# Cumulated forget terms from rounded part and rest, and value products issued alternately for two column halves

## What was changed

The spread log-sigmoids become two fp32r tiles, the rounded part and the rest, and the triangle gets an fp32r copy. For each head, two f32 products over 256 columns become two fp32r products over 256 columns (the first block's positions act on all columns) and two over 128 (the second block's positions act on its own columns alone). VectorE makes the rounded part, the rest and two spreads in place of one. In `weigh` the loops are exchanged, so that neighbouring products go to the two halves of TensorE's columns (`par`) in turn.

```diff
-        lsb = early(0, [TB, NH, P])
+        def early_rounded(part, n):
+            at = place[part] - part * KC * HALF
+            early(part, [n])
+            return rounded[RING + part][:, at:at + n]
+
+        lsb = [early_rounded(i, TB * NH * P).rearrange("p (n k) -> p n k", k=P) for i in range(2)]
+        tri_r = early_rounded(1, T)
+        ls_part = early_rounded(1, 2 * TB * NH).rearrange("p (i n) -> p i n", i=2)
@@ GpSimd, among the constants
+            pool.tensor_copy(tri_r[:, :], tri[:, P:P + T])
@@ TensorE
             for hh in range(NH):
                 h = 2 * (hh % 2) + hh // 2
-                pe.matmul(o[:, hh, :], lsb[:, 0, h, :], tri[:, P:P + T], start=True, stop=False)
-                pe.matmul(o[:, hh, :], lsb[:, 1, h, :], tri[:, 0:T], start=False, stop=True)
+                for i in range(2):
+                    pe.matmul(o[:, hh, :], lsb[i][:, h, :], tri_r[:, :], start=(i == 0), stop=False)
+                for i in range(2):
+                    pe.matmul(o[:, hh, P:T], lsb[i][:, NH + h, :], tri_r[:, 0:P], start=False, stop=(i == 1))
@@ TensorE, weigh
-                for hh in range(NH):
-                    par, j = hh // 2, hh % 2
+                for j in range(2):
                     for kc in range(b + 1):
-                        last = pe.matmul(bank[DH * par:DH * par + DH, 7, j * T + b * P:j * T + (b + 1) * P],
-                                         value(kc, 2 * j + par), probT[:, kc, hh * P:(hh + 1) * P],
-                                         start=(kc == 0), stop=(kc == b))
+                        for par in range(2):
+                            hh = 2 * par + j
+                            last = pe.matmul(bank[DH * par:DH * par + DH, 7, j * T + b * P:j * T + (b + 1) * P],
+                                             value(kc, 2 * j + par), probT[:, kc, hh * P:(hh + 1) * P],
+                                             start=(kc == 0), stop=(kc == b))
@@ VectorE
-            dve.tensor_copy(lsb[:, :, :, :], fs[:, 5].unsqueeze(3).broadcast_to([P, TB, NH, P]))\
-                .then_inc(s_lsb, 1)
+            fs5 = fs[:, 5].rearrange("p t h -> p (t h)")
+            link(dve.tensor_copy(ls_part[:, 0], fs5))
+            link(dve.tensor_tensor(ls_part[:, 1], fs5, ls_part[:, 0], ALU.subtract))
+            for i in range(2):
+                last = dve.tensor_copy(lsb[i], ls_part[:, i].unsqueeze(2).broadcast_to([P, TB * NH, P]))
+            last.then_inc(s_lsb, 1)
```

## The program it belongs to

```python
c = jnp.cumsum(jax.nn.log_sigmoid(f_logit), axis=1)           # (B,S,H): the forget terms
s = einsum('bqhd,bkhd->bhqk', qi, k) * scale
s = s + ci.transpose(0, 2, 1)[..., None] - c_k[:, :, None, :]
s = where(kpos[None, :] <= qpos[:, None], s, NEG_INF)
p = softmax(s)
out = einsum('bhqk,bkhd->bqhd', p, v)                         # the value products, both attentions
```

## Where the time went without the edit

| | before |
|---|---|
| time, median of 3 (lowest to highest) | 467.13 us (467.06 to 467.44) |
| span of the profiled execution | 465.4 us |
| TensorE matmul busy | 446.0 us (96%) |
| VectorE / ScalarE / GpSimd busy | 252.4 (54%) / 172.6 (37%) / 60.4 us (13%) |
| DMA moved | 140.96 MB |

### Its profile

How to read it: one execution, slowest core, us unless ns; L and a number is a source line. 1 busy time by engine, 2 the same in 40 slices (tenths; PEclk the granted TensorE clock), 3 DMA queues, 4 the chain that set the end, 5 groups by cost and what they waited for, 6 DMA issues and landing times.

```text
span 465.4 us, 7043 instructions
## 1 busy us (share of the span) xinstructions
PE 446.0 (96%) x2813; PEld 309.0 (66%) x2813; DVE 252.4 (54%) x528; ACT 172.6 (37%) x276; POOL 60.4 (13%) x67
## 2 busy tenths in 40 slices
PE   6999999999999999999999999999999999998790
PEld 5889999999999999988874434443444434442230
DVE  5069959989986776996791313231421413231147
ACT  4076475445475777253652101111132101111035
POOL 8974920000000000000014300000000000000000
PEclk9999999999999999999999999999999999999997
DMA  7993544533555544999959999999999999999952
GB/s 245 302 331 118 182 143 145 183 128 129 180 182 182 182 175 154 403 420 346 367 214 363 394 423 421 421 421 422 420 420 421 422 420 422 421 422 420 421 239 90
DMA packets 39215, 140.96 MB, mean 303 GB/s; under 512 B 6744, under 2 KB 10993, under 8 KB 26896
## 3 DMA queue, kind: packets, MB, share of 16 engines
q1 hardware_dynamic: 37856, 138.72, 76.6%
q10 hardware_dynamic: 752, 1.58, 1.0%
q0 software_dynamic: 576, 0.23, 0.3%
HBM read 139.47 MB, written 1.05 MB: 302 GB/s over the span
## 4 chain that ended last, share of the span: by engine, by line
PE 79%; SPq 9%; DMA 8%; DVE 1%; ACT 1%; issue 0%; DVEq 0%; ACTq 0%
PE bank L1129 20%; PE bank L1414 16%; SPq L469 9%; PE bank L1438 8%; PE bank L1039 6%; DMA ring<-in_expert_w_down_dram 6%; PE bank L1269 5%; PE bank L1010 4%; PE bank L1258 4%; PE bank L1344 2%; PE bank L1354 2%; DMA ring<-in_w_in_dram 2%; PE bank L971 2%; PE bank L1250 1%; PE bank L1052 1%; PE bank L1064 1%
## 5 line engine op out<-in xcount | busy, mean ns | idle before, releaser
L1414 PE MATMUL bank<-ring,gates 128*64 128x512 f32 x512 | 113.5, 594 | 3.7 <-DMA ring<-in_expert_w_up_dram 2.6
L1129 PE MATMUL bank<-rounded 128*128 128x256 f32 x768 | 95.0, 284 | 0.0
L1129 PEld LDWEIGHTS bank<-rounded 128*128 128x128 f32 x768 | 92.8, 192 | 0.8 <-issue 0.7
L1414 PEld LDWEIGHTS bank<-ring,gates 128*64 128x64 f32 x512 | 35.9, 137 | 72.7 <-issue 66.8
L1438 PE MATMUL bank<-ring,gates 128*64 128x512 f32 x256 | 57.8, 597 | 0.1
L1583 DVE TENSOR_TENSOR rounded<-ring,rounded 128x1024 fp32r<-128x1024 f32 x32 | 37.0, 1219 | 9.3 <-ACT rounded L724 9.3
L1438 PEld LDWEIGHTS bank<-ring,gates 128*64 128x64 f32 x256 | 17.2, 136 | 33.6 <-issue 29.9
L2012 DVE TENSOR_TENSOR rounded<-bank,rounded 128x512 fp32r<-128x512 f32 x16 | 11.1, 692 | 45.5 <-ACT rounded L939 36.4
L724 ACT ACTIVATE rounded<-ring 128x1024 fp32r<-128x1024 f32 x32 | 31.2, 1056 | 4.2 <-PE bank L1039 4.1
L2000 DVE SCALAR_TENSOR_TENSOR gates<-gates,bank 128x512 f32<-128x512 f32 x8 | 6.0, 747 | 48.7 <-PE bank L1414 48.7
L1039 PE MATMUL bank<-rounded 128*128 128x256 f32 x240 | 29.6, 284 | 0.0
(11 more groups left out here) (286 smaller groups left out, 596.8 us busy)
## 6 DMA issues: line engine op xcount, KB each, us to landing
ring<-in_expert_w_gate_dram SPq DMA_DIRECT2D x32, 1024.0 KB, 17.9
ring<-in_expert_w_up_dram SPq DMA_DIRECT2D x32, 1024.0 KB, 18.3
ring<-in_expert_w_down_dram SPq DMA_DIRECT2D x32, 1024.0 KB, 19.8
ring<-in_w_in_dram SPq DMA_DIRECT2D x10, 2048.0 KB, 7.8
ring<-in_w_branch_dram SPq DMA_DIRECT2D x2, 2048.0 KB, 7.9
ring<-in_w_out_dram SPq DMA_DIRECT2D x2, 2048.0 KB, 10.4
ring<-in_w_in_dram SPq DMA_DIRECT2D x3, 1024.0 KB, 15.7
ring<-in_w_in_dram SPq DMA_DIRECT2D x1, 1280.0 KB, 9.5
```

The source lines that it names most:

```text
L1129: last = pe.matmul(bank[:, b, c * T:(c + 1) * T], w[wpart][:, k, at:at + P], hT_part[hpart][:, k, :], start=(k == 0 and hpart == wpart), s ...
L1414: done = pe.matmul(bank[CAP * e:CAP * e + CAP, part % 2, :], xg[:, FC * h + k, c:c + CAP], w[:, e, k * HALF:(k + 1) * HALF], start=(h == 0 ...
```

## On the chip

New time over old: 1.0033, so close to no change.

| | before | after |
|---|---|---|
| time, median of 19 runs (lowest to highest) | 467.07 us (466.09 to 469.03) | 468.90 us (467.05 to 470.56) |
| ratio, 95% interval | | 1.0033 (1.0021 to 1.0046) |
| span of the profiled execution (its time) | 465.4 us (467.06) | 468.8 us (470.56) |

The kernel became 0.3% slower; a gain of 0.7% was forecast. The profiled execution after is the longest of its 19, so its lines show the loss at its largest; a second one (469.26 us) is shown with the experiments. Runs of one kernel here scatter by 1.5 to 5 us, in part because in some executions the granted clock also falls in the first projection (to 0.54 at 12 to 14 us in one that was profiled).

A forecast was written before the change was run, and what follows sets the result against it. TensorE was taken to bound the kernel where the change acts, with expert loads behind it depending on it too. Savings of 1.7 + 1.6 = 3.3 us, less a few tenths for waits, gave 464.0 us, range 462.8 to 465.9.

The forecast's parts named there:

- time saved on TensorE ahead of the experts moves the end by as much: TensorE before 240 us: time saved there should move the whole stream of expert loads, and the end, by the same amount.
- The forget terms save 1.7 us: Forget products on TensorE: eight f32 products, 3.44 us, become rounded ones, saving 0.9 to 2.0 us, likeliest 1.7.
- The value products save 1.6 us: Four groups of value products on TensorE: 4.2 us become 2.6 at 0.055 us per 128-column instruction, saving about 1.6 us.
- The added VectorE work makes the first maximum slip by 1 to 2 us: VectorE before the second scores: maximum, ready at 60.0 us, slips 1 to 2; scores needing it move from 63.9 to 62.2.
- The sum: Whole kernel: 1.7 + 1.6 = 3.3 us saved, less a few tenths for waits that come into view.
- The strongest way to the other side: VectorE additions slow beside GpSimd, first maximum at 66 us, TensorE waits nearly 4 us: about 468.5 us; slower given 0.04.

## Afterwards

### Why the prediction was wrong

The main cause of the measured loss: VectorE's added work, 0.9 us, put two more of its operations on the indexer's scores beside GpSimd's subtractions, where each takes 2.5 us in place of 0.5; the first softmax maximum came at 65.4 us in place of 60.0, and TensorE, which had come early to the scores behind it, waited 2.2 to 3.1 us and then ran some microseconds at 1.2 GHz, which cost 1.6 to 3.0 more. With GpSimd held back until those operations were done, and all else as after the change, the kernel took 465.75 us against 468.83; with the rest and its spread left out on VectorE, so that the forget terms are inexact, and the same TensorE instructions, 464.56.

- **That time saved on TensorE ahead of the experts moves the end by as much: right, and it holds for lost time too.** Between the profiled executions of before (467.06 us) and after (470.56 us) the gate projections began 81.17 - 76.71 = 4.5 us later, the value products gave back 2 x (1.51 - 1.02) = 1.0, and the span grew by 468.8 - 465.4 = 3.4 us.
- **The forget terms save 1.7 us: right.** From the first forget product to the value projection it was 51.50 - 47.28 = 4.22 us before and is 2.62 us with the new products, 1.6 less. A rounded product takes about 0.15 us over 256 columns (0.29 for a pair) and 0.085 over 128 (0.17 for a pair); the estimate was 0.12 and 0.06 to 0.2.
- **The value products save 1.6 us: mis-sized.** The two groups of eight gave 1.0 us, the two groups of four nothing (0.59 us before and after). The price came from long products in the experts, 0.055 us per 128 columns; in a group of eight it is 1.02 / 16 = 0.064, in one of four 0.59 / 8 = 0.074. Why the groups of four gain nothing was not tried. With the exchanged loops alone the kernel took 465.91 us, before 467.12.
- **The added VectorE work makes the first maximum slip by 1 to 2 us, within the 3.9 us of room before TensorE needs it: the step that failed.** The maximum slipped by 5.4 us. The work itself was priced well (1.29 us for two spreads against 0.70, and two operations of 0.17: 0.9 us). What stood behind it was priced as if it would only move. Before, the two-input operations on the second block's scores began at 40.48 us and GpSimd's subtractions at 41.08: two of the four started ahead of GpSimd and took 0.5 us, two took 2.5. After, all four start behind it and are slow, two more stalls of 2.0 us each. With the 0.9 us of added work and 0.4 us by which VectorE was late before it, that makes 5.3 us. With VectorE's added work alone, on the kernel before, the maximum slipped by 4.9 us, 0.9 + 4.0. The timeline before showed both prices on one line's group (three operations in 3.56 us), and the addition of a mask at 2.51 us there and, for the same size, at 0.43 us at 81.7 us, where GpSimd is idle. The Trainium skill, page "SBUF — State Buffer", section "Summary: rules for kernel authors", says that if VectorE has two SBUF inputs while the GpSimd operation reads SBUF, the second one to issue "**fully blocks**" until the first finishes. The traces agree: beside GpSimd such an operation takes 2.5 us, as long as one GpSimd subtraction (19.75 / 8 = 2.47), and the first of them ends at 44.25 us, just behind the subtraction that began ahead of it and ends at 43.98. Of the one-input operations the maximum searches are not held (0.29 us for 128 columns beside GpSimd, 0.43 for 256 without it); a scaling is (1.28 us for 128 columns beside it, 0.30 for 256 without it).
- **The sum took off only a few tenths for waits that come into view: wrong by the same step.** TensorE comes earlier to the second scores and the maximum later, so saving and slip add up at the wait: 1.6 + 5.4 against 3.9 us of room is 3.1 us of wait.
- **The clock was not in the sum.** In the profiled execution after the change TensorE stood still for 3.1 us, and the granted clock then was 0.50 to 0.52 from 66 to 72 us; the scores took 2.08 in place of 1.06 us and the 96 products 13.68 in place of 11.71. With 26 idle transposes in the wait the clock stayed at 1.00, the timeline has 1.13 and 11.78 us for the two, as before the change, and the kernel took 467.49 us in place of 468.9, though in another set of runs.
- **The strongest way to the other side came near to what happened**: the added VectorE operations running slowly beside GpSimd, a slip of 6 us, nearly 4 us of wait and 468.5 us. The place and the wait were right, the slow operations were others: the two spreads kept their 0.69 us each, and the score operations behind them were held. That 468.5 us lies so near the 468.9 measured is in part luck: the wait was shorter, 2.2 to 3.1 us, the clock was not in that figure, and 464.0 plus 4 makes 468.0. The rows that bore this way out (2.5 us operations beside GpSimd, less than a microsecond from the edge) were in the trace before, so it should have had a larger chance.

By medians, the two savings make 467.07 - 1.6 - 1.0 = 464.5 us; 468.9 was measured, so the wait and the clock took 4.4 us. Of the two profiled executions after the change, the one of 469.26 us holds a wait of 2.2 and 1.6 of clock, 3.8 us, the one of 470.56 us 3.1 and 3.0, 6.1 us; the median lies between them.

### What to carry to other kernels

When work is added ahead of operations that already run half beside another engine, look at which of them are slow there and count how many more will start behind that edge; the slip is the added work plus that count times the stall. Room before a wait is used up from both ends, by the earlier waiter and by the later result, and the price of a wait on TensorE has to allow for the lower clock that can follow it. Where two engines hinder each other for a short while, holding back the one with more room can be worth more than the work saved: here one wait on GpSimd made 468.83 into 465.75 us.

### What was not expected of the hardware

Here a stall lasted as long as the other engine's operation: a VectorE operation of 0.42 us took 2.51 beside GpSimd, and one of half the width (128 columns) 2.4 us, so the cost hardly depended on its own size. Behind TensorE's waits of 3.1 and 2.2 us for the first maximum the granted clock in 66 to 68 us was 0.50 and 0.55; behind waits of 1.2 and 1.1 us (VectorE's added work alone, and GpSimd held back) it stayed at 1.00 between 50 and 76 us. The length of one wait does not settle it: ahead of the first projection a wait of 1.25 us was followed by a clock of 0.54 in one execution (with the rest's spread left out), one of 2.6 us by 1.00 in another (the second of the kernel after).
